# A top-2-of-8 expert layer: tokens gathered for two experts at once in fp32r halves, with the experts written out

**Profile.** How to read it: one execution, slowest core, us unless ns; L and a number is a source line. 1 busy time by engine, 2 the same in 40 slices (tenths; PEclk the granted TensorE clock), 3 DMA queues, 4 the chain that set the end, 5 groups by cost and what they waited for, 6 DMA issues and landing times.

```text
span 2063.7 us, 31905 instructions
## 1 busy us (share of the span) xinstructions
PE 2017.1 (98%) x12003; PEld 1781.4 (86%) x12003; DVE 1564.5 (76%) x1675; ACT 1345.4 (65%) x1487; POOL 28.4 (1%) x40
## 2 busy tenths in 40 slices
PE   7999999999999999999899999999999999999997
PEld 7999999899979999999688888888888888888885
DVE  5658655644564677556699898989999899898985
ACT  5745455543455654454478787878878788787874
POOL 0000000000000000000100000000000000000000
PEclk9999999999999999999999999999999999999999
DMA  8545435555554545435399999999999999999991
GB/s 287 182 148 189 144 127 179 171 187 185 181 174 153 174 152 187 142 123 196 119 360 372 326 374 330 379 351 351 373 330 372 339 365 378 326 375 330 373 337 31
DMA packets 264485, 524.97 MB, mean 254 GB/s; under 512 B 9940, under 2 KB 12756, under 8 KB 264404
## 3 DMA queue, kind: packets, MB, share of 16 engines
q1 hardware_dynamic: 260948, 518.02, 71.7%
q10 hardware_dynamic: 3456, 5.80, 1.0%
HBM read 521.16 MB, written 1.05 MB: 253 GB/s over the span
## 4 chain that ended last, share of the span: by engine, by line
PE 94%; DVE 3%; ACT 1%; issue 1%; POOL 1%; DMA 0%; DVEq 0%; POOLq 0%; ACTq 0%; SPq 0%
PE ps L1462 29%; PE ps L1464 28%; PE ps L1463 28%; PE ps L1835 2%; PE ps L1896 1%; DVE w_lo L816 1%; PE ps L1627 1%; PE ps L1650 1%; PE ps L1567 1%; POOL small L1427 1%; DVE hT_lo L847 0%; PE ps L1571 0%; DVE arena L828 0%; PE ps L1852 0%; PE ps L1853 0%
## 5 line engine op out<-in xcount | busy, mean ns | idle before, releaser
L816 DVE TENSOR_TENSOR w_lo<-raw,w_hi 128x1024 fp32r<-128x1024 f32 x982 | 1174.0, 1222 | 298.0 <-ACT w_hi L447 253.9
L447 ACT ACTIVATE w_hi<-raw 128x1024 fp32r<-128x1024 f32 x982 | 1023.5, 1059 | 298.1 <-PE ps L1464 290.2
L1462 PE MATMUL ps<-w_hi,br_hi 128*128 128x512 f32 x1512 | 595.2, 394 | 2.9 <-DVE arena L864 2.4
L1464 PE MATMUL ps<-w_hi,br_lo 128*128 128x512 f32 x1512 | 590.3, 390 | 0.0
L1463 PE MATMUL ps<-w_lo,br_hi 128*128 128x512 f32 x1512 | 589.2, 390 | 0.0
L1462 PE MATMUL ps<-hT_hi,w_hi 128*128 128x256 f32 x1632 | 466.4, 286 | 10.4 <-DVE hT_lo L847 6.2
L1463 PE MATMUL ps<-hT_lo,w_hi 128*128 128x256 f32 x1632 | 462.6, 283 | 0.0
L1464 PE MATMUL ps<-hT_hi,w_lo 128*128 128x256 f32 x1632 | 462.5, 283 | 0.0
L1462 PEld LDWEIGHTS ps<-w_hi,br_hi 128*128 128x128 f32 x1512 | 284.3, 188 | 61.5 <-DVE arena L864 2.9
L1464 PEld LDWEIGHTS ps<-w_hi,br_lo 128*128 128x128 f32 x1512 | 284.2, 188 | 60.5
L1463 PEld LDWEIGHTS ps<-w_lo,br_hi 128*128 128x128 f32 x1512 | 284.5, 188 | 57.2
(11 more groups left out here) (238 smaller groups left out, 1390.4 us busy)
## 6 DMA issues: line engine op xcount, KB each, us to landing
raw<-in_moe_w_gate_dram SPq DMA_DIRECT2D x112, 1024.0 KB, 6.9
raw<-in_moe_w_up_dram SPq DMA_DIRECT2D x112, 1024.0 KB, 7.1
raw<-in_moe_w_down_dram SPq DMA_DIRECT2D x112, 1024.0 KB, 6.9
raw<-in_w_in_dram SPq DMA_DIRECT2D x92, 1024.0 KB, 5.1
raw<-in_w_branch_dram SPq DMA_DIRECT2D x12, 1024.0 KB, 5.0
raw<-in_dense_w_gate_dram SPq DMA_DIRECT2D x11, 1024.0 KB, 5.1
raw<-in_dense_w_up_dram SPq DMA_DIRECT2D x11, 1024.0 KB, 5.2
raw<-in_dense_w_down_dram SPq DMA_DIRECT2D x11, 1024.0 KB, 5.2
```

The costliest lines, as they stand in the source:

```text
L447: act.activation(w_hi[:, k % NSPL, cols], raw[:, k % RING, cols], ACT.Copy).then_inc(hi_ready, 1)
L816: dve.tensor_tensor(w_lo[:, k % NSPL, cols], raw[:, k % RING, cols], w_hi[:, k % NSPL, cols].bitcast(F32), ALU.subtract).then_inc(lo_ready, 1)
L1462: pe.matmul(o, l_hi, r_hi_, start=start, stop=False, skip_group_check=True)
L1464: return pe.matmul(o, l_lo, r_hi_, start=False, stop=True, skip_group_check=True)
```

**Starting point.**

| what | value |
|---|---|
| time, median of 3 (lowest to highest) | 2065.22 us (2063.92 to 2066.21) |
| the profiled execution: its own time, its span | 2065.54 us, 2063.7 us |
| busy in the span: PE, PEld, DVE, ACT | 98%, 86%, 76%, 65% |
| chain that ended last, by engine | PE 94%, DVE 3%, ACT 1%, issue 1%, POOL 1% |
| expert weights (gate, up, down) | 3 x 112 loads of 1024 KB, 6.9 to 7.1 us from issue to landing |
| weight splits, each of 128x1024, x982 | DVE 1222 ns, ACT 1059 ns |
| expert matmuls, 128x512, x4536 | 390 to 394 ns each, pipelined |

**Task.**

```python
def swiglu(h, wg, wu, wd):
    return (jax.nn.silu(h @ wg) * (h @ wu)) @ wd

def moe_swiglu(h, router, wg, wu, wd):          # h (256, 1024), wg/wu (8, 1024, 3584), wd (8, 3584, 1024)
    logits = jnp.einsum('bsd,de->bse', h, router).astype(jnp.float32)
    top_val, top_idx = lax.top_k(logits, TOP_K)                   # TOP_K = 2
    top_w = jax.nn.softmax(top_val, axis=-1)
    combine = jnp.einsum('bsk,bske->bse', top_w,
                         jax.nn.one_hot(top_idx, N_EXPERTS, dtype=jnp.float32)).astype(h.dtype)
    out = jnp.zeros_like(h)
    for e in range(N_EXPERTS):
        out = out + combine[..., e:e + 1] * swiglu(h, wg[e], wu[e], wd[e])
    return out
```

**Modification.**

- The tokens `xn` are split once into fp32r halves `xn_hi` and `xn_lo`. The gather then works for two experts at once: for each of 8 blocks of channels and 2 blocks of tokens, two fp32r matmuls of 256 columns, with a selection matrix for both experts side by side. It is done in four pieces (`j`), each leaving through its own PSUM bank, and, but for the first pair, in chunks 2 to 5 of every odd expert.
- The expert's output is scaled by the combine weight when it is added to the token's sum (`comb`), except for every fourth expert, which keeps the scaling by slot (`weigh`, `cslot`) in its output.
- The eight experts are written out; the loop over sweeps stays.
- The two hidden halves alternate (`hidden_half`), and the last chunk is turned between the two down units of the chunk before.
- The new tables lie over parts of the arena that the mixer has left; the dummy matmuls (`keep_awake`) behind the first gather are gone.

```diff
-        arena = sb("arena", [P, 20 * 1024])
+        rk = sb("rk", [P, 8])
+        comb = sb("comb", [P, 4])
+        cslot = sb("cslot", [P, 1])
+        nsw_i = sb("nsw_i", [P, 1], I32)
+        hS = sb("hS", [P, NH * HD])[:, :]
+        with nc.sbuf_tensor("arena", [P, 20 * 1024], F32) as arena:
+            pass
+        sb("arena_below", [P, 8 * 1024])
+        moe = sb("moe", [P, 10 * 1024], F32R)
+        sb("arena_above", [P, 2 * 1024])
...
+        selct = hT_hi[:, 4:6, :].rearrange("p a s -> p (a s)")
+        sel = hT_hi[:, 6:8, :]
         minus_half = sb("minus_half", [P, 8])
-        nsw_i = sb("nsw_i", [P, 1], I32)
+        xg_hi = moe[:, 0:3072].rearrange("p (e k s) -> p e k s", e=3, k=KT)
+        xg_lo = moe[:, 3072:6144].rearrange("p (e k s) -> p e k s", e=3, k=KT)
+        xn_hi, xn_lo = moe[:, 6144:8192], moe[:, 8192:10240]
...
+        def pair_slots(xg, b, k0):
+
+            return xg[:, 0:b + 1:b, k0:k0 + 2, :].rearrange("p e k s -> p k e s")
+
+        def hidden_half(br, c):
+
+            return br[:, 0, 512 * (c % 2):512 * (c % 2) + 512]
+
+        def gather_bank(j):
+            return bank(2 + j % 2).rearrange("p (k e s) -> p k e s", k=2, e=2)
...
-            def gathered(it):
-
-                act.wait_ge(e_gath, it + 1)
-                act.activation(br_hi[:, 1, :], ps[:, 1024:2048], ACT.Copy).then_inc(e_xhi, 1)
+            def split_tokens():
+                for t in range(NT):
+                    a = slice(DM * t, DM * t + DM)
+                    act.wait_ge(xn_scaled, t + 1)
+                    act.activation(xn_hi[:, a], xn[:, a], ACT.Copy).then_inc(xn_hi_ready, 1)
+
+            def gathered(pair, b, j):
+
+                act.wait_ge(e_gath, pair * 4 + (j + 1))
+                act.activation(pair_slots(xg_hi, b, 2 * j), gather_bank(j), ACT.Copy).then_inc(e_xhi, 1)
...
+                def expert(quad, e):
+                    it = quad * 4 + e
+                    turns = it * TURNS_EXP + turn0
+
+                    def turn(c):
+                        act.wait_ge(e_turn, it * NEC + (c + 1 + ONE))
+                        act.activation(hidden_half(br_hi, c), bank(6), ACT.Copy).then_inc(e_thi, 1)
+
+                    for u in range(2, U_EXP):
+                        split(turns, k0 + u)
+                        if u == U_EXP - 2:
+                            turn(NEC - 1)
+                        c, step = divmod(u + 2, 6)
+                        if step == 3 and c < NEC or u == 3:
+
+                            c = 0 if u == 3 else c
+                            unit_done(act, turns, k0 + (1 if u == 3 else u - 2))
+                            if c:
+                                act.wait_ge(e_hid, it * NEC + c)
+                            act.activation(msg, bank(4), ACT.Silu).then_inc(e_sg, 1)
+                            if c:
+                                turn(c - 1)
+                            if e % 2 and 2 <= c < 6:
+                                gathered(quad * 2 + (e + 1) // 2, SLOT[(e + 2) % 4], c - 2)
+                    split(turns, k0 + U_EXP)
+                    split(turns, k0 + U_EXP + 1, [0])
+
+                    unit_done(act, turns, k0 + U_EXP - 1)
+                    if e == 3:
+                        act.wait_ge(e_weigh, quad + 1)
+                        act.activation(ye_hi, ps[:, 0:1024], ACT.Identity, scale=cslot[:, :])\
+                           .then_inc(e_yhi, 1)
+                    else:
+                        act.activation(ye_hi, ps[:, 0:1024], ACT.Copy).then_inc(e_yhi, 1)
+                    split(turns, k0 + U_EXP + 1, [1])
...
-            def select(it):
+            def select(pair):
 
                 tab = rt[:, RT_TAB:RT_TAB + 4 * TAB].rearrange("p (r c) -> p r c", r=4)
-                dve.tensor_copy(rk[:, :].rearrange("p (r a) -> p r a", a=1), tab[:, :, bass.ds(it, 1)])\
+                dve.tensor_copy(rk[:, :].rearrange("p (r a) -> p r a", a=2), tab[:, :, bass.ds(pair * 2, 2)])\
                    .then_inc(e_rank, 1)
-                dve.wait_ge(e_rank, it + 1)
+                dve.wait_ge(e_rank, pair + 1)
                 for t in range(NT):
-                    dve.tensor_scalar(sel[:, P * t:P * t + P], iota, rk[:, t:t + 1], None, ALU.is_equal)\
-                       .then_inc(e_sel, 1)
-
-            def gathered(it):
-
-                dve.wait_ge(e_xhi, it + 1)
-                dve.tensor_tensor(br_lo[:, 1, :], ps[:, 1024:2048], br_hi[:, 1, :].bitcast(F32), ALU.subtract)\
-                   .then_inc(e_xlo, 1)
-
-            def accumulate(it, t):
+                    for a in range(2):
+                        dve.tensor_scalar(sel[:, t, P * a:P * a + P], iota, rk[:, 2 * t + a:2 * t + a + 1], None,
+                                          ALU.is_equal).then_inc(e_sel, 1)
+
+            def split_tokens():
+                for t in range(NT):
+                    a = slice(DM * t, DM * t + DM)
+                    dve.wait_ge(xn_hi_ready, t + 1)
+                    dve.tensor_tensor(xn_lo[:, a], xn[:, a], xn_hi[:, a].bitcast(F32), ALU.subtract)\
+                       .then_inc(xn_lo_ready, 1)
+
+            def gathered(pair, b, j):
+
+                dve.wait_ge(e_xhi, pair * 4 + (j + 1))
+                dve.tensor_tensor(pair_slots(xg_lo, b, 2 * j), gather_bank(j), pair_slots(xg_hi, b, 2 * j).bitcast(F32),
+                                  ALU.subtract).then_inc(e_xlo, 1)
+
+            def hold(it, pair):
+
+                dve.wait_ge(e_gath, pair * 4 + 4)
+                dve.tensor_copy(selct, bank(7)).then_inc(e_slots, 1)
+                dve.wait_ge(e_acc, it * 2 + 3)
+                dve.tensor_copy(comb[:, :], rk[:, 4:8]).then_inc(e_comb, 1)
+
+            def accumulate(it, e, t, held):
 
                 dve.wait_ge(e_scat, it * 2 + (t + 1))
                 dve.wait_ge(e_acc, it * 2 + (1 + t))
                 a = yacc[:, DM * t:DM * t + DM]
-                dve.tensor_tensor(a, a, bank(2, 1024), ALU.add).then_inc(e_acc, 1)
+                if e == 0:
+                    dve.tensor_tensor(a, a, bank(2, 1024), ALU.add).then_inc(e_acc, 1)
+                else:
+                    c = 2 * t + (e - 1) % 2
+                    dve.wait_ge(e_comb, held)
+                    dve.scalar_tensor_tensor(out=a, in0=bank(2, 1024), scalar=comb[:, c:c + 1], in1=a,
+                                             op0=ALU.mult, op1=ALU.add).then_inc(e_acc, 1)
...
+                    for u in range(2, U_EXP):
+                        split(turns, k0 + u)
+                        if u == 3:
+                            accumulate(it, e, 0, quad * 2 + (e + 1) // 2)
+                        if u == 5:
+                            hidden(0)
+                            accumulate(it, e, 1, quad * 2 + (e + 1) // 2)
+                            if e % 2 == 0:
+                                hold(it, quad * 2 + e // 2)
+                            if e == 3:
+                                dve.wait_ge(e_weigh_pe, quad + 1)
+                                dve.tensor_copy(cslot[:, :], bank(6)[:, 0:1]).then_inc(e_weigh, 1)
+                        c, step = divmod(u + 2, 6)
+                        if step == 3 and 0 < c < NEC:
+                            turn(c - 1)
+                        if step == 3 and e % 2 and 2 <= c < 6:
+                            gathered(quad * 2 + (e + 1) // 2, SLOT[(e + 2) % 4], c - 2)
+                        if step == 5 and c:
+                            hidden(c)
+                        if step == 5 and c == 1 and e % 2:
+                            select(quad * 2 + (e + 1) // 2)
+                        if u == U_EXP - 2:
+                            turn(NEC - 1)
...
-            def gather(it):
-
-                pe.wait_ge(e_sel, (it + 1) * 2)
-                for k in range(KT):
+            def gather(pair, j):
+
+                if j == 0:
+                    pe.wait_ge(e_sel, (pair + 1) * 4)
+                if j >= 2:
+                    pe.wait_ge(e_xlo, pair * 4 + (j - 1))
+                for a in range(2):
+                    k = 2 * j + a
+                    o = bank(2 + j % 2)[:, S * a:S * a + S]
                     for t in range(NT):
-                        ins = pe.matmul(ps[:, 1024 + P * k:1024 + P * k + P],
-                                        xn[:, DM * t + P * k:DM * t + P * k + P], sel[:, P * t:P * t + P],
-                                        start=(t == 0), stop=(t == NT - 1))
+                        for part in (xn_hi, xn_lo):
+                            ins = pe.matmul(o, part[:, DM * t + P * k:DM * t + P * k + P], sel[:, t, :],
+                                            start=(a == 0 and t == 0 and part is xn_hi),
+                                            stop=(t == NT - 1 and part is xn_lo), skip_group_check=True)
+                if j == 3:
+                    for a in range(2):
+                        for t in range(NT):
```

(206 more changed lines are left out.)

12 lines of the change are left out of this document (removed).

**Forecast.** TensorE was taken to set the expert stage's pace; 15.4 us less gathering and about 1 us at the start, against 1.5 us of stalls, gave 2050.3 us, range 2045 to 2059.

**After the run.** About level: a run takes 0.14% more time than it did.

The changed kernel took 2068.1 us (median of 20; 2065.76 to 2069.4) beside 2064.76 us (median of 20) for the kernel before in the same comparison: ratio 1.0014, 95% interval 1.0008 to 1.0021. It lies within 0.2% of the kernel before, on the slower side, where 2050.3 us had been forecast.

A forecast was written before the change was run, and what follows sets the result against it.

The forecast's parts named there:

- The step that failed: Expert stage: what the change takes from TensorE's stream comes off the end, matmuls removed less added, 37.4 - 22.0 = 15.4 us.
- Gathering: Expert stage: nine gathers, 37.4 us, give way to five pair gathers, 21.3 us, and slot weights, 0.7 us; 15.4 us saved.
- The start of the stage: Start of the expert stage: cutting the serial split of all 1024 columns into overlapped pieces gains perhaps 1 us.
- The last turning: Between an expert's last down units: the turn replaces the gather as cover for the hidden split and was expected to fit.
- The two narrow margins: Experts without a gather, about 120 us: VectorE already busy 113 us, weight DMA asked for 367 GB/s; 1.5 us for short stalls.
- The strongest rival of the forecast: Expert stage: weight DMA at its limit near 355 GB/s plus code fetches, experts still 124 us; 2066 us, no separate chance given.

**Why the prediction was wrong.**

**What was forecast, and what happened.** The forecast was 2050.3 us, from 15.4 us less gathering, about 1 us at the start of the stage and 1.5 us of stalls. The kernel took 2068.1 us beside 2064.76, a ratio of 1.0014 (1.0008 to 1.0021).

**The main cause.** The change saved the gathering it was to save, and lost as much again because every gate and up product became slower. The gathered tokens moved to a new tile, `moe`, and TensorE loads its weights for all 2688 gate and up products of 512 columns from there. The tile begins 448 bytes beyond a multiple of 512, while the streamed halves of the experts' weights (`w_hi`, `w_lo`) begin 128 beyond one. In this relation the products start 233.3 ns apart instead of 227.0, which is 2688 x 6.3 ns = 16.9 us. With the tile pushed 192 bytes further, so that the two agree within 512 bytes, and nothing else touched, the changed kernel took 2051.08 us beside 2065.26 (ratio 0.993, 0.9913 to 0.9946) and the products were back at 227 ns. In the other direction, the kernel before with only its token and hidden halves pushed 64 bytes further took 2088.53 us beside 2065.11, and with all operands of these products pushed by the same 64 bytes 2065.76 beside 2065.26. So the cost hangs on the relative place of the two operands, and it ate the whole gain.

**The step that failed.** The sum counted only the matmuls that the change removes and adds. It gave the 2688 gate and up products that stay no term at all, and no reason for that. They stay in number and shape, but one of their operands has a new address, and each took 6.3 ns more. The diff does show that the tile is new and that tables were put ahead of the arena; the byte at which it starts has to be read from the allocation. A term of 6.3 ns, too small to be looked for in a single matmul, was multiplied by 2688.

**Gathering: right, and a little low.** It was forecast that nine gathers of 4.16 us would give way to five of 4.26 us and 0.7 us of slot weights. The pair gather measured about 4.1 us, its 256-column products 116 ns instead of the 120 assumed. In the loop this is 8 x 4.16 = 33.3 us less 4 x 4.1 + 0.7 = 17.1 us, or 16.2 us saved. Counted from the turning in front of it, a gather before cost rather 4.24 us: 4.59 us passed from that turning to the next product of the expert, against 0.36 where no gather stood between. That is another 0.6 us over eight.

**The start of the stage: right.** About 1 us had been forecast. In the profiled executions the first gate product came 2.2 us earlier, but part of this stands already in front of the router and varies between executions. From the router's last product of 256 columns to the first gate product it was 13.6 us in the kernel before and in both its shifted forms, and 12.55 to 12.59 us in the changed kernel and both its shifted forms: 1.1 us less.

**The last turning: wrong.** The change turns an expert's last hidden chunk between two down units, and it was said that this would fit, at no cost. In every expert TensorE waits there for VectorE's hidden product, since the turning comes one unit after the up products here and four units after them elsewhere. PE's timeline of the changed kernel, the idle time before a matmul in brackets:

```profile
1257.58 0.39 PE L1539 MATMUL ps<-w_hi,br_lo 128*128 128x512 f32 x1
1258.25 0.65 PE L1993 MATMUL ps<-cst,arena 128*128 128x128 f32 x4 [0.28 <-DVE arena L1396]
1258.66 0.48 PE L1537 MATMUL ps<-w_hi,br_hi 128*128 128x512 f32 x1
```

From the last product to the turning it is 0.67 us instead of 0.23, so 0.44 us, and 3.5 us over eight experts. The bracket shows only 0.28 of it, as it is counted from the modelled end of a pipelined matmul. The list of waits names the same, eight times, and it stayed when the tile was moved by 192 bytes (3.6 us). It is PE's only wait in the whole stage of that run (total us, times, longest):

```profile
PE ps L1994 <- DVE arena L1397: 2.4, 8, 0.3
```

The stage nearly adds up: 16.2 saved, 16.9 and 3.5 lost, a net loss of 4.2 us where the traces show 3.2. Of the remaining 1.0 us, 0.6 is the higher price of the old gathers from above. The rest is not traced in full; before, the 48 products behind each gather and loop boundary took 0.11 to 0.15 us more than at their even pace (11.05 us instead of 10.90 at most).

**The two narrow margins: held.** It was feared that the weight DMA, at 353 to 365 GB/s, or VectorE would stop TensorE, and 1.5 us were put in for that. In the changed kernel neither was put to the test, since the slower products held the pace back. With the tile moved by 192 bytes they were, and neither stopped it beyond the last turning. In that run, a window that carried 368 GB/s, and ScalarE's waits before its weight splits in the whole stage (total us, times, longest):

```profile
1029.00:1153.00 124.00, 123.70 (x560) 102.12 (x559) 117.10 (x107) 99.90 (x103) 0.00 (x0) 1.00 1.01 368
```

```profile
ACT w_hi L469 <- PE ps L1540: 193.5, 611, 1.2
```

The splits waited for TensorE to free a half 611 times, and no wait was put down to a DMA. A DMA share of 1.01 was therefore no limit here. The strongest rival of the forecast, a weight DMA at its limit with the fetches of the written-out code on top, had 2066 us. It named nearly the measured time with the wrong mechanism: the fetches grew only from 0.97 to 1.51 MB, and with the tile moved the same DMA carried the same weights in 17 us less. That this run's 2051.08 us lie so near the 2050.3 of the forecast is partly luck: the stalls that were feared did not come, the turning cost 3.6 us that were not in the sum, and the old gathers had been dearer than counted.

**What stays open.** Three relations are known to be slow and one to be fast: loaded against streamed operand, 64 bytes apart and 320 and 384 apart modulo 512 are slow, 0 is fast. Whether the period is 256 or 512 bytes was not tried, nor what in the memory makes it so. For products of 256 columns the same relation did not cost anything (117 ns with the streamed operand 64 bytes off, 120 with both in step), and no run shows why the two lengths differ. The last stretch behind the experts was 1.6 us longer in the profiled execution at a lower granted clock (0.88 against 0.92). With the tile moved by 192 bytes it was 52.3 us as before, and the kernel before with all operands 64 bytes further had 53.8 us at 0.88, so both kernels show both values and it is not laid to the change.

**What to carry to other kernels.**

When a change gives an operand of the hot matmuls a new tile, or puts other tables in front of it, compute the start address of the loaded and the streamed operand and keep them equal modulo 512 (shown here for fp32r products of 512 columns with a load each); then compare the distance from start to start of the matmuls that the change was not to touch. A sum of what is added and removed holds only if the rest keeps its price, and one unit of a hot loop read in the timeline is enough to see it. When a faster part brings nothing, a few bytes of padding are an experiment that changes no work and no order, and tells a cost of layout from one of waits.

**What the runs showed of the hardware.**

For fp32r matmuls of 512 columns, each with its own load of 128x128 weights, at the full clock:

| kernel | loaded tokens, start modulo 512 | streamed w, start modulo 512 | start to start |
|---|---|---|---|
| before | 128 | 128 | 227 ns |
| before, all operands 64 further | 192 | 192 | 227 ns |
| before, loaded halves 64 further | 192 | 128 | 233 ns |
| after | 448 | 128 | 233 ns |
| after, `moe` 64 further | 0 | 128 | 233 ns |
| after, `moe` 192 further | 128 | 128 | 227 ns |

The page "TensorE: Matmul & The Clock Gate" of the Trainium skill, in its section "Step-by-step: what each phase is for", says that TensorE has two read ports and that loading the next weights takes no read bandwidth from the running matmul. The loads do overlap here, as every timeline shows; yet the pace of the stream depends on where the loaded weights lie against the streamed operand, by 6 ns in 227, and there the measurement decides. In products of 256 columns a shift by 64 bytes made the distance 117 ns instead of 120, so the sign is not the same for every length. That a shift by 64 bytes could cost 1.2% of a kernel (2088.53 against 2065.11 us) had not been expected.
